# The sixth chunk's halo products on VectorE, the halo's channels turned after the first own tile, three second-tap products on ScalarE

## What was changed

`DVE_CHUNKS` gets the sixth chunk (c = 5), whose four tiles hold two row steps each; its products go to the first accumulator, once the first sum has read it, and a third `sum_halo` stands behind the down-projection's tile 9. `HALO_TILES` lists VectorE's tiles, now 20 instead of 16; `DVE_FIRST` and `DVE_TILES` say how many stand before the first convolution and in each one, before its end and before its gate. `halo_channels` moves from behind the own product's step 5 of chunk 0 to behind step 0, and the norm's factor on VectorE (`halo_factors`) to behind VectorE's third tile. For chunks 0, 1 and 2 ScalarE makes the second tap's product (`conv_second`), right behind `conv_begin` and ahead of the next halo copy. The channels of the last chunk move from behind down tile 7 to behind tile 11, and the last halo copy on ScalarE behind `conv_begin` of chunk 4. `conv_taps` no longer adds; `conv_end` does both adds.

```diff
 BROWS = BRANCHES * PAIRS * HROWS
 BIASES = 4
-DVE_CHUNKS = (3, 4)
-DVE_FIRST, DVE_TILES = 7, [(1, 2), (1, 2), (1, 2)]
-SUM_BEHIND, CHANNELS_BEHIND = 1, {3: CHUNKS - 2, 7: CHUNKS - 1}
+DVE_CHUNKS = (3, 4, 5)
+DVE_FIRST, DVE_TILES = (3, 9), [(2, 1), (2, 1), (2, 1), (1, 1)]
+ACT_TAPS = 3
+SUM_BEHIND, CHANNELS_BEHIND = {1: 1, 9: 2}, {3: CHUNKS - 2, 11: CHUNKS - 1}
 WARM = 18
 HALO_PLACE = SPAIRS
...
 N_HALO = up_tile(DVE_CHUNKS[0], 0)[0]
+HALO_TILES = [(c, k) for c in DVE_CHUNKS for k in range(0, KT, CHUNK // CHUNK_BLOCKS[c])]
+def halo_products(tiles):
+    return sum(HALO * CHUNK // CHUNK_BLOCKS[c] for c, _ in HALO_TILES[:tiles])
 def last_up_tile(c):
...
         conv, th = late_sb("conv", [P, 2, SIDES, CHUNK, OWN]), late_sb("th", [P, 2, CHUNK, OWN])
         fgain = late_sb("fgain", [P, DH])
         acc = [late_sb("acc", [P, HALO, CHUNK * P * SIDES]), acc_last]
+        acc.append(acc[0])
         late_p = place[0]
         wh, wl = sb("wh", [P, SPLIT_RING, D], F32R), sb("wl", [P, SPLIT_RING, D], F32R)
...
         c_step, c_shifted, c_scaled = sem("c_step"), sem("c_shifted"), sem("c_scaled")
         oT_even, oT_odd, x1_done, hT2_done = sem("oT_even"), sem("oT_odd"), sem("x1_done"), sem("hT2_done")
         tap_done, taps_added, own_ready = sem("tap_products_done"), sem("taps_added"), sem("own_of_chunk_ready")
+        conv1 = sem("second_products_done")
         u_copied, conv_done, silu_done = sem("u_copied"), sem("conv_done"), sem("silu_done")
         act_done, aT_done, y_added, x2_done, out_done = (
             sem("act_done"), sem("aT_done"), sem("y_added"), sem("x2_done"), sem("out_done"))
...
                     wait_low(sp, split_index(before))
                 elif before is not None:
                     wait_used(sp, before)
-                    if N_HALO <= before < N_HALO + len(DVE_CHUNKS) * KT:
-                        sp.wait_ge(halo_mult, HALO * (before - N_HALO + 1))
+                    if N_HALO <= before < N_HALO + len(HALO_TILES):
+                        sp.wait_ge(halo_mult, halo_products(before - N_HALO + 1))
                 elif s == RING:
                     sp.wait_ge(scores_ready, SPAIRS)
                 elif s == RING + LATE_C2:
...
                         a.activation(conv[:, c % 2, side, b, :], uT[:, c % 2, side, b, HALO:Q], ACT.Identity, bias=vec[:, V_CB + m:V_CB + m + 1],
                                      scale=vec[:, V_TAP + 2 * 2 * FT + m:V_TAP + 2 * 2 * FT + m + 1]).then_inc(conv0, 1)
+            def conv_second(c):
+                act.wait_ge(uhT_done, SIDES * (c + 1))
+                if c:
+                    act.wait_ge(conv_done, c)
+                for side in range(SIDES):
+                    for b in range(CHUNK_BLOCKS[c]):
+                        m = channel(c, side, b)
+                        a.activation(taps[1][:, side, b, :], uT[:, c % 2, side, b, 1:1 + OWN], ACT.Copy,
+                                     scale=vec[:, V_TAP + 2 * FT + m:V_TAP + 2 * FT + m + 1]).then_inc(conv1, 1)
             u_copy_own(0)
             u_copy_halo(0)
             for c in range(1, CHUNKS - 2):
...
                 channels_first(c - 1)
                 channels_halo(c - 1)
                 conv_begin(c - 1)
+                conv_second(c - 1)
                 u_copy_halo(c)
                 gate_tanh_(c - 1)
             u_copy_own(CHUNKS - 2)
...
             conv_begin(CHUNKS - 3)
             u_copy_own(CHUNKS - 1)
             u_copy_halo(CHUNKS - 2)
-            u_copy_halo(CHUNKS - 1)
             gate_tanh_(CHUNKS - 3)
             for c in (CHUNKS - 2, CHUNKS - 1):
                 channels_first(c)
                 channels_halo(c)
                 conv_begin(c)
+                if c < CHUNKS - 1:
+                    u_copy_halo(CHUNKS - 1)
                 gate_tanh_(c)
             act.wait_ge(x1_squared, 1)
             for z in range(2):
...
             v_.tensor_tensor(hT2h[:, :, 0:HALO].rearrange("p (q k) t -> p q k t", q=4),
                              tr[1][:, 0:DQ].rearrange("p (k q t) -> p q k t", q=4, t=HTOK)[:, :, :, 0:HALO],
                              mgain.rearrange("p (q k) -> p q k", q=4).unsqueeze(3).broadcast_to([P, 4, KT // 4, HALO]), ALU.mult).then_inc(hT2_done, 1)
-            dve.wait_ge(rows_ready, 1)
-            v_.tensor_scalar(meansq[:, TB + 2:TB + 4], sc[1][:, DQ:DQ + 2], 1.0 / D, EPS, ALU.mult, ALU.add).then_inc(mean_done, 1)
+            def halo_factors():
+                dve.wait_ge(rows_ready, 1)
+                v_.tensor_scalar(meansq[:, TB + 2:TB + 4], sc[1][:, DQ:DQ + 2], 1.0 / D, EPS, ALU.mult, ALU.add).then_inc(mean_done, 1)
             def conv_taps(c):
...
                 dve.wait_ge(uhT_done, SIDES * (c + 1))
                 if c:
                     dve.wait_ge(conv_done, c)
-                for tap in range(2):
+                for tap in range(1 if c < ACT_TAPS else 2):
                     first = V_TAP + tap * 2 * FT
                     factors_ = vec[:, first:first + 2 * FT].rearrange("p (s m) -> p s m", s=SIDES)[:, :, CHUNK * c:CHUNK * c + n]
                     v_.tensor_tensor(taps[tap][:, :, 0:n, :], uT[:, c % 2, :, 0:n, tap:tap + OWN], factors_.unsqueeze(3).broadcast_to([P, SIDES, n, OWN]),
                                      ALU.mult).then_inc(tap_done, 1)
-                dve.wait_ge(tap_done, 2 * c + 2)
+            def conv_end(c):
+                n = CHUNK_BLOCKS[c]
+                dve.wait_ge(tap_done, c + 1 + max(0, c + 1 - ACT_TAPS))
+                dve.wait_ge(conv1, convs(min(c, ACT_TAPS - 1)))
                 v_.tensor_tensor(taps[0][:, :, 0:n, :], taps[0][:, :, 0:n, :], taps[1][:, :, 0:n, :], ALU.add).then_inc(taps_added, 1)
-            def conv_end(c):
-                n = CHUNK_BLOCKS[c]
                 dve.wait_ge(conv0, convs(c))
                 dve.wait_ge(taps_added, c + 1)
                 v_.tensor_tensor(conv[:, c % 2, :, 0:n, :], conv[:, c % 2, :, 0:n, :], taps[0][:, :, 0:n, :], ALU.add).then_inc(conv_done, 1)
...
                 for i in range(first, end):
-                    tile, k, acc_ = slots[slot_of(N_HALO + i)[0]], i % KT, acc[i // KT]
+                    c, k0 = HALO_TILES[i]
+                    tile, acc_ = slots[slot_of(N_HALO + i)[0]], acc[DVE_CHUNKS.index(c)]
+                    w, per = CHUNK_BLOCKS[c] * P * SIDES, CHUNK // CHUNK_BLOCKS[c]
                     wait_tile(dve, N_HALO + i)
-                    for t in range(HALO):
-                        if k == 0:
-                            v_.tensor_scalar(acc_[:, t, :], tile[:, :], hT2h[:, k, t:t + 1], 1.0, ALU.mult, ALU.mult).then_inc(halo_mult, 1)
-                        else:
-                            dve.wait_ge(halo_mult, HALO * (i - 1) + t + 1)
-                            v_.scalar_tensor_tensor(acc_[:, t, :], tile[:, :], hT2h[:, k, t:t + 1], acc_[:, t, :], ALU.mult, ALU.add).then_inc(halo_mult, 1)
+                    if c == CHUNKS - 1:
+                        dve.wait_ge(halo_summed, 1)
+                    for k in range(k0, k0 + per):
+                        part = tile[:, w * (k - k0):w * (k - k0) + w]
+                        for t in range(HALO):
+                            if k == 0:
+                                v_.tensor_scalar(acc_[:, t, 0:w], part, hT2h[:, k, t:t + 1], 1.0, ALU.mult, ALU.mult).then_inc(halo_mult, 1)
+                            else:
+                                dve.wait_ge(halo_mult, halo_products(i) + HALO * (k - k0 - 1) + t + 1)
+                                v_.scalar_tensor_tensor(acc_[:, t, 0:w], part, hT2h[:, k, t:t + 1], acc_[:, t, 0:w], ALU.mult, ALU.add).then_inc(halo_mult, 1)
             dve.wait_ge(hT2_done, 2)
-            halo_tiles(0, DVE_FIRST)
-            i = DVE_FIRST
+            halo_tiles(0, DVE_FIRST[0])
+            halo_factors()
+            halo_tiles(*DVE_FIRST)
+            i = DVE_FIRST[1]
             for c in range(CHUNKS):
                 before_end, before_gate = DVE_TILES[c] if c < len(DVE_TILES) else (0, 0)
                 conv_taps(c)
...
                 c = DVE_CHUNKS[i]
-                pe.wait_ge(halo_mult, HALO * KT * (i + 1))
+                pe.wait_ge(halo_mult, halo_products(sum(z <= c for z, _ in HALO_TILES)))
+                w = CHUNK_BLOCKS[c] * P // 2
                 for t in range(HALO):
                     for q in range(4):
-                        m = t_.matmul(bank[2 + c % 2][HTOK * q:HTOK * q + HTOK, 0:DQ], pick[:, t, :], acc[i][:, t, DQ * q:DQ * q + DQ],
+                        m = t_.matmul(bank[2 + c % 2][HTOK * q:HTOK * q + HTOK, 0:w], pick[:, t, :], acc[i][:, t, w * q:w * q + w],
                                       start=(t == 0), stop=(t == HALO - 1))
                 m.then_inc(halo_summed, 1)
...
                     for z in range(SIDES):
                         m = t_.matmul(bank[c % 2][OWN * z:OWN * z + OWN, 0:w], hT2[:, k, :], side(k, z), start=(k == 0), stop=(k == KT - 1))
                     if c in DVE_CHUNKS:
-                        m.then_inc(whole, 1)
```

(14 more changed lines are left out.)

## The program it belongs to

```python
def conv_glu_mlp(h, w_up, conv_w, conv_b, w_down):      # h (512, 1024), w_up (1024, 5632), w_down (2816, 1024)
    T = h.shape[1]
    u = h @ w_up
    u_pad = jnp.pad(u, ((0, 0), (CONV_WIDTH - 1, 0), (0, 0)))
    w = conv_w.astype(u.dtype)
    u = sum(w[i] * u_pad[:, i:i + T] for i in range(CONV_WIDTH)) + conv_b.astype(u.dtype)
    a, g = jnp.split(u, 2, axis=-1)
    return (jax.nn.silu(g) * a) @ w_down
```

## The kernel as it stood

| what | before |
|---|---|
| time, median of 3 runs | 228.58 us (227.08 to 229.68) |
| profiled execution, its own time | 227.66 us |
| its span (first to last instruction) | 225.9 us, cores 224.3 to 225.9 us |
| granted TensorE clock, cores | 0.995 to 0.999 |
| TensorE matmul busy | 220.0 us (97%), 1516 instructions |
| VectorE busy | 130.9 us (58%), 219 instructions |
| ScalarE busy | 86.0 us (38%), 197 instructions |
| 16 DMA engines, 160 to 210 us | share 0.95 to 1.04, 297 to 344 GB/s |

### Profiler output for the unedited kernel

How to read it: one execution, slowest core, us unless ns; L and a number is a source line. 1 busy time by engine, 2 the same in 40 slices (tenths; PEclk the granted TensorE clock), 3 DMA queues, 4 the chain that set the end, 5 groups by cost and what they waited for, 6 DMA issues and landing times.

```text
span 225.9 us, 3839 instructions; the slowest of 8 cores (224.3 to 225.9 us)
## 1 busy us (share of the span) xinstructions
PE 220.0 (97%) x1516; PEld 136.3 (60%) x1516; DVE 130.9 (58%) x219; ACT 86.0 (38%) x197; POOL 43.0 (19%) x71
## 2 busy tenths in 40 slices
PE   8999999999999999999999999999999999999991
PEld 8888763688887677778887534343434333634341
DVE  4347752773776625442558302079999989925513
ACT  4238701684351745562213101010435444816301
POOL 3000502409950223746000000040000000000000
PEclk9999999999999999999999999999999999999999
DMA  5978998899994100199999999999999999999701
GB/s 130 255 201 275 310 329 289 231 271 287 321 318 143 61 35 0 14 266 303 323 348 330 329 345 337 299 303 336 309 331 332 328 353 318 321 304 340 292 1 46
DMA packets 17298, 57.94 MB, mean 257 GB/s; under 512 B 1920, under 2 KB 2560, under 8 KB 17280
## 3 DMA queue, kind: packets, MB, share of 16 engines
q1 hardware_dynamic: 16560, 56.50, 78.6%
q10 hardware_dynamic: 720, 1.20, 1.7%
HBM read 57.43 MB, written 0.26 MB: 255 GB/s over the span
## 4 chain that ended last, share of the span: by engine, by line
PE 52%; issue 32%; DMA 7%; DVE 2%; SPq 1%; ACT 1%; POOL 1%; POOLq 0%; ACTq 0%; DVEq 0%
PE bank L1342 9%; DMA xT_s<-xT 7%; PE bank L1362 6%; PE bank L1157 6%; PE bank L1372 3%; PE bank L1275 3%; PE bank L1119 3%; PE bank L1164 3%; PE bank L1120 3%; PE bank L1121 3%; PE bank L1247 3%; PE bank L1462 2%; PE bank L1134 2%; DVE wl L826 1%; ACT wh L600 1%
## 5 line engine op out<-in xcount | busy, mean ns | idle before, releaser
L1462 PE MATMUL bank<-slot,hT 128*64 128x512 f32 (+1 forms) x192 | 39.3, 560 | 0.0
L1462 PEld LDWEIGHTS bank<-slot,hT 128*64 128x64 f32 x192 | 13.2, 137 | 22.7 <-issue 21.5
L826 DVE TENSOR_TENSOR wl<-slot,wh 128x1024 fp32r<-128x1024 f32 x11 | 16.3, 1486 | 13.6 <-ACT wh L600 13.6
L522 POOL TENSOR_TENSOR rstd_tok<-meansq,half_pow 128x6 f32<-128x6 f32 (+2 forms) x3 | 2.8, 947 | 106.2 <-DVE meansq L1100 70.8
L600 ACT ACTIVATE wh<-slot 128x1024 fp32r<-128x1024 f32 x11 | 11.7, 1061 | 27.1 <-DMA slot<-weights 15.1
L912 DVE CUSTOM_DVE_ANT_0 prob<-bank,bias 128x512 f32<-128x512 f32 x17 | 10.9, 688 | 12.1 <-PE bank L1247 9.9
L1496 PE MATMUL bank<-slot,aT 128*64 128x512 f32 x76 | 17.2, 597 | 0.0
L1362 PE MATMUL bank<-slot,blk 128*128 128x256 f32 x64 | 17.2, 383 | 0.0
L1075 DVE SCALAR_TENSOR_TENSOR acc_last<-slot,hT2h,acc_last 128x1024 f32<-128x1024 f32 x14 | 17.2, 1278 | 0.0
L1075 DVE SCALAR_TENSOR_TENSOR acc<-slot,hT2h,acc 128x1024 f32<-128x1024 f32 x14 | 16.9, 1277 | 0.0
L549 POOL TENSOR_TENSOR blk<-c,vec 128x256 f32<-128x256 f32 x16 | 14.9, 973 | 6.4 <-ACT c L607 6.4
(11 more groups left out here) (214 smaller groups left out, 371.2 us busy)
## 6 DMA issues: line engine op xcount, KB each, us to landing
slot<-weights SPq DMA_DIRECT2D x101, 512.0 KB, 15.8
xT_s<-xT SPq DMA_DIRECT2D x8, 256.0 KB, 7.7
tab<-positions ACTq DMA_DIRECT2D x1, 673.5 KB, 4.0
slot<-weights SPq DMA_DIRECT2D x2, 256.0 KB, 5.2
x<-x_own SPq DMA_DIRECT2D x1, 256.0 KB, 7.1
fgain<-final_gain SPq DMA_DIRECT2D x1, 256.0 KB, 18.0
out<-result SPq DMA_DIRECT2D x1, 256.0 KB, 2.0
wg<-w_gate ACTq DMA_DIRECT2D x1, 192.0 KB, 8.1
```

Of the source, the lines that this page charges most:

```text
L826: v_.tensor_tensor(wl[:, r, :], slots[slot_of(SPLIT[i])[0]][:, :], wh[:, r, :].bitcast(F32), ALU.subtract).then_inc(dve_low, 1)
L1462: m = t_.matmul(bank[c % 2][OWN * z:OWN * z + OWN, 0:w], hT2[:, k, :], side(k, z), start=(k == 0), stop=(k == KT - 1))
```

## Forecast, written ahead of the run

TensorE was taken to bound the time where the change acts: 228.6 us, less 1.4 us of its work, plus 2.1 us of two stalls, gave 229.3 us, range 227.0 to 232.0 us.

## Timing with the edit

New time over old: 0.9955, so close to no change.

| what | before | after |
|---|---|---|
| time, median of 18 runs each | 228.15 us | 226.99 us |
| ratio to before | | 0.9955, 95% interval 0.9936 to 0.9974 |
| profiled execution, its own time | 227.66 us | 226.32 us |
| its span | 225.9 us (core 2) | 224.5 us (core 5) |
| spans of the eight cores | 224.3 to 225.9 us | 223.5 to 224.5 us |

The kernel became 0.45% faster, 1.0 us.

The account below looks back on a forecast made before the run.

Parts of the forecast that it names:

- That TensorE bounds it, and the gain of 1.36 us: TensorE, gapless from 142 to 220 us, loses 1.96 us of sixth-chunk halo products and gets a third summing of about 0.6 us.
- The start of VectorE at 147 us: VectorE's halo tiles: start hardly moves, as the fourth chunk's first tile lands late; put at 147 us by bytes still to move.
- the sum: Forecast time: 228.6 us, less 1.4 us of TensorE work, plus 2.1 us of stalls, giving 229.3 us.
- The stalls of 0.8 and 1.3 us: TensorE waits for halo copies before turning channels: copies end at 184.4 and 194.5 us, TensorE arrives at 183.6 and 193.2 us.
- The path: VectorE's later first convolution delays ScalarE's tanh, then the copies and products behind it, then the halo copy TensorE needs.
- The later sums and products are just in time.: Behind the two halo-copy stalls, the later sums and products come just in time; no further stall was added.
- The other side: Fourth chunk's tiles there at 144 us, VectorE starts 4 us earlier, no stall, 227.2 us; faster by over 1% given 0.05.

## Afterwards

### Why the prediction had the gain right and the stalls wrong

The prediction said: TensorE gains 1.36 us, two stalls of together 2.1 us more than eat it, 229.3 us. Measured were 226.99 us against 228.15, a ratio of 0.9955 (0.9936 to 0.9974).

**The main cause.** TensorE bounds the MLP, and the change takes 1.31 us of work from it: the sixth chunk's halo products, 1.96 us, go away, a third summing of 0.64 us comes. 0.35 us of it is lost again, as TensorE's work is interrupted once more at the start of the MLP, and the stalls that were forecast do not occur. With these products put back on TensorE, and all else of the change kept, the kernel took 1.0020 times the time before (1.0009 to 1.0032), and TensorE's stretch from the MLP's first product to the last down tiles went from 74.57 to 75.88 us. Before the change it was 75.53 us.

**That TensorE bounds it, and the gain of 1.36 us.** Right, measured 1.31 us.

**The start of VectorE at 147 us.** Nearly right: it was 147.89 us on the slowest core, 146.3 to 148.5 us over the eight. VectorE was ready at 143.45 us and waited 4.43 us for the tile. With only the halo's channels put back behind step 5, VectorE could begin 5.98 us after TensorE's first own product; in the changed kernel it began 4.97 to 6.94 us after it, earlier by 0.5 to 1.0 us on three cores and not earlier on the five others. No core's stretch is the shorter for it, and the next point shows that the earlier channels cost.

**A cost that the sum left out.** The halo's transposes behind step 0 break TensorE's row of own products a second time, and its work up to the seventh step grows from 6.01 to 6.36 us. It is not a wait for VectorE, whose sum was ready 0.45 us before the transposes. With only this part undone the stretch was 74.22 instead of 74.57 us on seven of eight cores. 1.31 - 0.35 = 0.96 us is the gain in the trace.

**The stalls of 0.8 and 1.3 us. This step failed.** The prediction had VectorE's first convolution end at 176 us, the halo copy behind it at 184.4 us and TensorE there at 183.6 us. The path is right: with two tiles more ahead of that convolution TensorE stalled 1.95 and 1.10 us and the profiled run took 229.3 us. Measured in the changed kernel, the convolution ended at 174.2 us, the copy at 180.8 us, and TensorE arrived at 183.46 us. The durations on the path were too long:
- All eleven tiles were priced at 2.4 us, from a row of 12 accumulating operations. The first tile of each chunk needs no accumulator and takes a different operation: 1.41 us for its two, and two of the eleven tiles are such. That is 2 us less. The kernel before shows the short ones too, 1.42 us for two: the row was read for its start time and not for its duration.
- The sum for that end, 147 + 11 x 2.4 + 2.1, is 175.5 us and was entered as 176.
- ScalarE's second products were priced at the first ones' 2.76 us. They took 2.00 us, 0.76 us less, as they have no bias column.
- The copies around them were priced at 1.8 us and took 1.2 us (174.59 to 175.78 us). In all, the chain from the convolution's end to the halo copy's end was laid at 8.4 us and took 6.6 us.

So there were 2.65 us of room in place of a stall, and 1.50 us in the next round. The forecast put the convolution's end 1.8 us too late and made the chain behind it 1.8 us too long; only VectorE's start erred the other way, by 0.9 us. That turned a gain of 0.45% into a forecast loss of 0.3%.

The Trainium skill bears on two of these prices. *VectorE: DVE Perf Modes*, section "Mode 2×_2P — use both read ports for one tensor", says that a `tensor_scalar` from SBUF can make two results a cycle, as both read ports serve one tensor, which an operation on two tensors cannot have. The trace agrees in the direction, with 746 ns without an accumulator against 1280 ns with one for 128x1024; that is 0.58 of the time, not half. *ScalarE: Activation LUTs*, section "What ACT_TABLE_LOAD costs", gives 93 ns more for each `[128,1]` operand that is a pointer; the trace agrees, with 426 ns with the bias column against 333 ns without it.

**"The later sums and products are just in time."** True: on the slowest core VectorE's last halo product ends at 205.25 us, 2.1 us ahead of the third summing at 207.38 us. But this hangs on more than was made of it. With no second products on ScalarE VectorE is 0.6 us later per chunk, and the kernel took 1.0022 times the time before (0.9984 to 1.0060): three of eight cores, those whose weights came late, lost 0.8 to 2.1 us, most of it at the fifth chunk's channels. On the worst of them 0.7 us was a stall of another kind, for the norm's factor, which the change put behind VectorE's third tile. The prediction counted ScalarE's products as a burden on the first two halo copies; on the later one they are a relief. The change needs them on a late core.

**The other side.** The prediction's strongest way to a faster kernel was tiles landing at 144 us. In the profiled execution the earliest core began at 146.28 us, and the kernel was faster without it. In the execution of a kernel that differs only in the form of ScalarE's second products, two cores did begin at 143.9 to 144.0 us, and their stretch was the same 74.57 us: an earlier tile brings nothing once the stalls are gone.

What stays open: whether the kernel with the channels back behind step 5 is faster on the clock. Its ratio 0.9948 (0.9915 to 0.9981) covers that of the change.

### What to carry to other kernels

When a piece of work moves off the bounding engine, its gain is read from one row; whether it is kept hangs on a chain over other engines, and there the margin is the small difference of two long sums of durations. Price every operation of that chain by a row of its own kind (first products without accumulator, products without bias), and give the range the size of the summed error. An engine that takes its work in order carries the lateness of one engine to the next: look which copy stands behind a wait for the engine that was given the work. Moving a piece of work earlier costs the bounding engine something even without a wait, if it breaks a row of like matmuls: here 0.35 us. Compare a stretch of the bounding engine on all cores, not the total: where nothing stalled it repeated within 0.01 us, while the times scattered by a per cent.

### What the runs showed of the hardware that was not expected

- On 128x1024 float32 in SBUF VectorE's `TENSOR_SCALAR` took 0.746 us and `SCALAR_TENSOR_TENSOR` 1.28 us (in a row one started every 1.2 us): the product without an accumulator costs 0.6 of that with one.
- On 128x64 a `[128,1]` bias column cost ScalarE 93 ns (426 against 333 ns), and Identity without it was as fast as Copy.
- The same weight tile, asked for by the same program, came 146.3 to 148.5 us into the span on the eight cores of one execution, and 143.9 to 148.6 us in that of the kernel with other forms of ScalarE's second products. Where an engine's margin is 1 to 2 us this spread decides which core stalls.
- Two transposes put between the own matmuls cost TensorE 0.35 us more than the same two put next to the row sums, with no wait for another engine to be seen: 6.36 us against 6.01 us for the same matmuls.
